# An encoder with expert-choice experts: the order of the high and low matmuls within a chunk of expert weights

**Profiler page.** How to read it: one execution, slowest core, us unless ns; L and a number is a source line. 1 busy time by engine, 2 the same in 40 slices (tenths; PEclk the granted TensorE clock), 3 DMA queues, 4 the chain that set the end, 5 groups by cost and what they waited for, 6 DMA issues and landing times. The chain is left out here.

```text
span 4736.8 us, 77591 instructions
## 1 busy us (share of the span) xinstructions
PE 4157.4 (88%) x27116; PEld 3956.4 (84%) x27116; DVE 2882.1 (61%) x5073; ACT 1930.1 (41%) x3259; POOL 977.1 (21%) x1411
## 2 busy tenths in 40 slices
PE   6989988999996939999999958898879399999998
PEld 5878878899895829999999958887868399999998
DVE  6666655555454466777777746555632777777775
ACT  3433423222222215555555533334322255555554
POOL 3042141334331001111111113321300011111111
PEclk9999999998996969999999969898989699999999
DMA  2000001000003436777777620000043477777774
GB/s 81 13 23 12 12 20 41 21 21 22 21 21 114 154 105 211 239 236 233 232 237 237 208 87 14 28 15 28 11 152 116 142 234 233 236 233 232 232 236 136
DMA packets 475407, 578.11 MB, mean 122 GB/s; under 512 B 14464, under 2 KB 435840, under 8 KB 475136
## 3 DMA queue, kind: packets, MB, share of 16 engines
q1 hardware_dynamic: 438944, 508.53, 32.5%
q0 software_dynamic: 14336, 50.34, 4.7%
q10 hardware_dynamic: 21856, 15.88, 1.1%
HBM read 508.49 MB, written 66.21 MB: 121 GB/s over the span
## 5 line engine op out<-in xcount | busy, mean ns | idle before, releaser
L1302 DVE TENSOR_TENSOR wl<-raw,wh 128x2048 fp32r<-128x2048 f32 x384 | 879.5, 2291 | 276.0 <-ACT wh L1260 275.0
L1260 ACT CAST wh<-raw 128x2048 fp32r<-128x2048 f32 x384 | 733.1, 1909 | 24.6 <-DMA raw<-in_w_gate 22.4
L1409 PE MATMUL ps_g<-xT,wh 128*128 128x384 f32 x2048 | 604.6, 361 | 3.9 <-DVE xT L1308 3.2
L1409 PE MATMUL ps_u<-xT,wh 128*128 128x384 f32 x2048 | 597.3, 358 | 0.0
L151 PE MATMUL psP<-wh,hTh 128*128 128x384 f32 (+1 forms) x1344 | 487.3, 363 | 62.3 <-DVE identr L582 41.3
L771 PE MATMUL psP<-V,pT 128*128 128x64 f32 x3456 | 486.9, 283 | 50.7 <-ACT pT L561 34.0
L771 PEld LDWEIGHTS psP<-V,pT 128*128 128x128 f32 x3456 | 458.6, 204 | 80.8 <-ACT pT L561 64.2
L1411 PE MATMUL ps_g<-xT,wl 128*128 128x192 f32 x2048 | 479.5, 255 | 0.0
L1411 PE MATMUL ps_u<-xT,wl 128*128 128x192 f32 x2048 | 477.6, 254 | 0.0
L152 PE MATMUL psP<-wl,hTh 128*128 128x384 f32 (+1 forms) x1344 | 473.0, 352 | 0.0
L153 PE MATMUL psP<-wh,hTl 128*128 128x384 f32 (+1 forms) x1344 | 473.0, 352 | 0.0
(11 more groups left out here) (170 smaller groups left out, 8315.9 us busy)
## 6 DMA issues: line engine op xcount, KB each, us to landing
raw<-in_w_gate SPq DMA_DIRECT2D x128, 1024.0 KB, 5.2
raw<-in_w_up SPq DMA_DIRECT2D x128, 1024.0 KB, 5.2
raw<-in_w_down SPq DMA_DIRECT2D x128, 1024.0 KB, 5.3
xb<-in_x SPq DMA_DIRECT2D x24, 512.0 KB, 4.2
out_y<-yb SPq DMA_DIRECT2D x24, 512.0 KB, 5.2
h_rows<-hb SPq DMA_DIRECT2D x24, 512.0 KB, 3.6
xb<-out_y SPq DMA_DIRECT2D x24, 512.0 KB, 4.5
wraw<-in_w_a SPq DMA_DIRECT2D x24, 384.0 KB, 3.1
```

Of the source, the lines that this page charges most:

```text
L1260: act.copy(wh[:, j % SPL], raw[:, j % RAW]).then_inc(w_high, 1)
L1302: dve.tensor_tensor(wl[:, j % SPL], raw[:, j % RAW], wh[:, j % SPL].bitcast(F32), ALU.subtract)\
L1409: both = lambda **fl: pe.matmul(ps[:, f, 0:2 * CAP], wh[:, j % SPL, k, fs], moving[:, k].rearrange("p h c -> p (h c)"), **fl)
```

**Timings so far.**

- median of three runs: 4737.15 us (4735.09 to 4737.2)
- span of the profiled execution: 4736.8 us
- TensorE busy: 4157.4 us, 88%
- weight loads busy: 3956.4 us, 84%
- VectorE busy: 2882.1 us, 61%
- ScalarE busy: 1930.1 us, 41%
- GpSimd busy: 977.1 us, 21%
- DMA, mean over the span: 122 GB/s

**Computes.**

```python
def expert_choice_moe(h, w_router, w_gate, w_up, w_down):
    ...
    gates, idx = lax.top_k(aff.T, cap)
    xe = xt[idx]
    hid = jax.nn.silu(jnp.einsum('ecd,edf->ecf', xe, w_gate)) * jnp.einsum('ecd,edf->ecf', xe, w_up)
    ye = jnp.einsum('ecf,efd->ecd', hid, w_down)
    contrib = (gates[..., None] * ye.astype(jnp.float32)).astype(h.dtype).reshape(-1, d)
    y = jnp.zeros_like(xt).at[idx.reshape(-1)].add(contrib)
```

**Patch.** In each chunk the matmuls of `wh` for k=0 to 6 of both blocks now come first, 14 in a row; then for each block the eight of `wl`, and the last of `wh` (k=7), which closes the block. At the chunk's head TensorE waits on `w_high` in place of `w_low`, and it waits on `w_low` ahead of the first matmul of `wl`. Sums, banks, sizes and all other engines are as they were; only the order in which products are added to a bank differs.

```diff
--- before.py
+++ after.py
@@ -1395,27 +1395,28 @@
 
                 pe.wait_ge(x_low, e * XB + XB)
                 for j, (kind, c) in enumerate(chunks):
-                    pe.wait_ge(w_low, e * N + j + 1 + RAW)
+                    pe.wait_ge(w_high, e * N + j + 1)
 
                     pe.wait_ge(summed, e * N + j + (0 if kind == "d" else 1))
                     ps = banks(kind, c)
                     moving = hT if kind == "d" else xT
+
+                    def both(f, k, **fl):
+                        return pe.matmul(ps[:, f, 0:2 * CAP], wh[:, j % SPL, k, f * P:(f + 1) * P],
+                                         moving[:, k].rearrange("p h c -> p (h c)"), **fl)
+
+                    for f in range(FB):
+                        for k in range(KD - 1):
+                            if j == 2 * NCH and f == 0 and k in (0, KD - 2):
+
+                                pe.wait_ge(h_low, e * NCH + (NCH - 1 if k == 0 else NCH))
+                            both(f, k, start=(k == 0), stop=False)
+                    pe.wait_ge(w_low, e * N + j + 1 + RAW)
                     for f in range(FB):
                         for k in range(KD):
-                            if j == 2 * NCH and f == 0 and k in (0, KD - 2):
-
-                                pe.wait_ge(h_low, e * NCH + (NCH - 1 if k == 0 else NCH))
-                            fs = slice(f * P, (f + 1) * P)
-                            both = lambda **fl: pe.matmul(
-                                ps[:, f, 0:2 * CAP], wh[:, j % SPL, k, fs], moving[:, k].rearrange("p h c -> p (h c)"), **fl)
-                            high = lambda: pe.matmul(
-                                ps[:, f, 0:CAP], wl[:, j % SPL, k, fs], moving[:, k, 0, :], start=False, stop=False)
-                            if k < KD - 1:
-                                both(start=(k == 0), stop=False)
-                                high()
-                            else:
-                                high()
-                                ins = both(start=False, stop=True)
+                            pe.matmul(ps[:, f, 0:CAP], wl[:, j % SPL, k, f * P:(f + 1) * P], moving[:, k, 0, :],
+                                      start=False, stop=False)
+                        ins = both(f, KD - 1, start=False, stop=True)
                     ins.then_inc(used, 1)
                     if j == 2 * NCH - 1 and not last:
```

**Predicted.** TensorE's stream and few waits were taken to bound the expert phases. 4737 + 1 (pace) + 21 (wait for hT) = 4759 us, forecast as 4757 us, +0.4%; range 4739 to 4775 us.

**After the run.** The edit hardly moved the run time (+0.44%).

The changed kernel takes 4756.97 us (median of 4 runs, 4756.26 to 4760.0) against 4736.95 us for the kernel before (4 runs, 4735.09 to 4737.2): a ratio of 1.0044, with a 95% interval of 1.0029 to 1.0058. It is slower by 20 us, 0.4%, as forecast, and the size is that of the forecast (4757).

A forecast was written before the change was run, and what follows sets the result against it.

The forecast's parts named there:

- What bounds: In the two expert phases, 1939 us, TensorE's stream and few waits set the end; the change touches nothing outside.
- (c): First down chunk: six low matmuls move behind the wait for hT; 0.67 us lost per expert, 21.4 us in all.
- (a): Every chunk: high matmuls (wh, 384 columns) mostly follow one another and gain 0.045 us per chunk.
- (b): Every chunk: low matmuls (wl, 192 columns) in runs of eight take mostly 0.112 us each, losing 0.048 us per chunk.
- (d): Waits on w_high at the chunk's head and w_low in mid chunk: both already met, nothing gained, cost set at nothing.
- The clock: Longer stall at hT in a layer's last expert: no risk, since at 1.4 us the clock stayed at 1.00.
- Rival 1: Runs of low matmuls are paced by columns, not weight loads: 113 us less, about 4640 us, faster; 4%.
- Rival 2: Runs of low matmuls at 0.109 us, high ones at 0.173: -18 us against +21, 4740 us, no change; 20%.
- Rival 3: High matmuls keep 0.177 us in the expert phases, or the mid-chunk wait costs something: 4777 us, slower; 16%.
- Rival 4: The wait for hT does not grow, since its chain comes earlier: +1 us, 4738 us; 5%.

The follow-up runs named there:

- half width: The changed kernel with low matmuls (wl) 96 columns wide in place of 192, leaving out part of the computation; ratio 1.0060 against the kernel before.
- wait hidden: Kernel before, but the first down chunk alternates k=0 to 5 of both blocks, then k=6 and 7 of both; ratio 0.9939, repeated 0.9957.
- pairs: Kernel before with order high, high, low, low for k=0 to 5 in all chunks except the first down chunk; ratio 1.0014.

**Why the prediction was right, point by point.**

**What bounds.** The growth was all in the expert phases (19.1 us there, -1.4 elsewhere), as said.

**(c), the wait for hT.** Forecast: 0.67 us per expert, from 0.65 to 1.32, 2.1 us in the last expert of a layer, 21.4 us in all. Measured: 0.71 (0.65 to 1.36), 2.17 at the longest, and 23 us from the two lists of waits. Counted as the work that now stands behind the wait, which is what the term meant, it is 21.9 us, 0.68 per expert. The experiments show the cause: with the one chunk changed alone the same stretch costs the same 21.9 us; with the eleven others changed the wait is as before; six more H ahead of the wait shorten it by what they last.

**(a) and (b), the pace.** Forecast: they cancel, 4.575 us a chunk after. Measured: 4.560 for gate and up in all experts of the profile. H after H is 0.173 to 0.174 and L after L 0.111 to 0.112, as read from the earlier trace rows, the H that closes a run of L 0.176 or 0.180 (0.178 said). That the terms nearly cancel held; the sum was 0.015 us a chunk too high for gate and up. The gate and up chunks gave back 4.5 us. The down chunks did not: the prediction gave them the pace of the others, and the second and third of an expert became 0.03 us longer each, which is about the 1.7 us lost there. So 21.9 - 4.5 + 1.7 = 19.1 us came out in the expert phases, where the sum had 22 and the forecast 20. The time met the forecast to the microsecond by chance: the spans differ by 17.7 us and the medians by 20.0, and the forecast had 20. Two numbers of the working are a little off: the lower bound of L is 2 x (0.108 + 7 x 0.109) = 1.742, not 1.738, and the bounds of the two terms together come to -19 and +22 us, not -18 and +19. The forecast does not hang on them.

The chain of reasons for taking 0.112 for a run of L, from scores of 128 columns and not from transposes, mattered for the forecast: at 0.109 I would have said no change. The experiment at half width shows that a row with fewer columns was a fair one to take, since the columns do not count there.

**(d), the waits on w_high and w_low.** Worth nothing and costing nothing, shown by the kernel with the wait back at the head.

**The clock.** Here the prediction was wrong, in a side remark. It said that the longer stall is no risk for the clock, from a stall of 1.44 us. At 2.17 us the clock did fall to 1.2 GHz for 3.4 us, in three of the six places of the three kernels with this stall and full width, 1.6 us each time, and in one of the two places of the kernel at half width, there for 6.8 us. It had no part in the profile of the changed kernel; whether it is in some of its timed runs is open.

**The rivals.** Rival 1 (columns pace L) is refuted by the half width. Rival 2 (runs of L at 0.109) is refuted by the 0.111 to 0.112 of L; its chunks of 4.52 us did not come either, 4.56 was measured. Rival 3 did not come: no expert of the changed kernel had the slower pace. Rival 4 (an earlier chain) is refuted by a chain that is the same to 0.01 us.

**What stays open.** Why an expert of an alternating kernel has chunks of 4.56 in one case, 4.61 in another and 4.547 in a few. In the four profiles of alternating gate and up chunks the slower pace was in 11 of 32 experts (before), in 1 (one chunk of twelve changed), in 10 and in 2 (wait hidden, twice); in all seven profiles with these chunks grouped there was none. That the grouped order spares it is likely from this, not shown, and no timed comparison told the two apart.

**What to carry to other kernels.**

When an in-order engine waits in the middle of a stretch for a chain of other engines, what counts is how much work stands ahead of the wait, not how well the stretch is paced; a regrouping must be read for what it moves across each wait. Here 0.65 us of short matmuls moved behind one wait cost 0.68 us in each of 32 experts, and moving independent work of the second block ahead of it brought the kernel below where it started. A pace that the trace does not show in the new order is best taken from a run that is bound by the same thing, here most likely the weight load, even with another number of columns.

**What the runs showed of the hardware.**

- The distance of two matmuls depends on both neighbours by a few nanoseconds: a 384-column one takes 0.173 to 0.174 us in a long run and 0.176 to 0.180 after a short one; a 192-column one 0.108 after a long one and 0.111 to 0.112 after another short one. Chunks of 32 of them repeat to the nanosecond or two throughout the gate and up chunks of an expert: in the alternating order 4.560, 4.613 or 4.547 us from load to load, in the grouped one 4.560, in pairs 4.587.
- Halving the columns of the short matmuls left their distance at 0.111 us; with 128x128 weights the distance is 0.11 us at 192, 128, 96, 64 and 16 columns. With 64 rows of weights and 64 columns it is 0.06.
- A stall of 2.17 us inside an otherwise dense stream was followed in four of eight cases by 1.2 GHz, for 3.4 us three times and 6.8 us once, beginning 0.3 to 1.5 us after the stall ended. A stall of 1.44 us was not, in six cases.
